# A third projection weight buffer over the sample rows, two buffers for positional rows, and two tiles' rows loaded ahead of the weights

## The chip, the cores and the metric

The kernel runs on one core of a Trainium2 chip. The time is what the device takes for one execution, in microseconds (us), and lower is better. The core has five engines with one instruction stream each: TensorE (PE in the profile, with its weight loads as PEld), VectorE (DVE), ScalarE (ACT), GpSimd (POOL) and SyncE (SP). Each engine works through its own stream in order and meets the others only at semaphores. SP issues the plain transfers (DMA) between the device's memory and the on-chip buffers; POOL issues the gathers of rows by index.

## What is computed

Two layers of a hybrid backbone, with the same weights for two groups of rows: 128 context rows and 512 sample rows, each 1024 wide, in float32. In every layer the rows are normalised and modulated, multiplied by one wide input projection, sent through three kinds of bidirectional scans, projected back, and then through a mixture of single-row experts.

```python
h = x_prompt                                   # 128 rows
for l in range(DEPTH): h, st = layer(h, c_ctx[None, :], zero_st, l)
h = x_sample + _grid_pos_embed(512, 1024)      # 512 rows
for l in range(DEPTH): h, _ = layer(h, c, cached_states[l], l)

def _layer(x, cond, st, ...):
    sh1, sc1, g1, sh2, sc2, g2 = jnp.split(silu(cond) @ w_ada + b_ada, 6)
    u = _ln(x) * (1 + sc1) + sh1
    mix, new_st = _mixer(u, st, w_in, ...)     # starts with u @ w_in, 3136 columns
    x = _ln(ALPHA * x + g1 * mix) * ln1_w + ln1_b
    u = _ln(x) * (1 + sc2) + sh2
    return _ln(ALPHA * x + g2 * _peer(u, ...)) * ln2_w + ln2_b, new_st
```

`_peer` picks 128 of 16384 experts for every row; each expert is one row of `peer_u` (a dot product with the row) and one row of `peer_v` (a weighted sum).

## The kernel before, in words

The 640 rows are five tiles of 128 rows: tile 0 holds the context, tiles 1 to 4 the samples. The work is cut into four rounds `r` (`GROUPS`): round 0 is the context tile in layer 0, round 1 the four sample tiles in layer 0, rounds 2 and 3 the same in layer 1. Each round has three stages, input projection ("ip"), scan ("sc") and the rest of the mixer ("mx"), and all engines meet between stages (`arrive`, `go`).

**The input projection**, which the change is about, first normalises its tiles one after the other (`normed` on DVE: for round 1 the add of the positional rows, L1007; statistics, L1009; normalised rows into `U`, L1016). PE transposes `U` (L1764), and DVE scales and shifts the transposed blocks into `UT` (L1026), for which it needs the two columns `SCF` and `SHF` that SP loads from `modd` (L688, L689) and to which DVE adds one first (L1020). Then PE multiplies by thirteen blocks of columns: a small one (b0, weights `WS`, L1791) and twelve of 256 columns (b1 to b12; L1803 for the first six, L1808 for the last six). The weights of b1 to b12 are 1 MB each and go alternately into two buffers `WB`; `load_w` (L661) is issued by SP when the block that last read the buffer is done, which is two blocks before the one that needs it. DVE and ACT move the results out of PSUM, SP stores them to memory, and beside this run a small convolution and the gates (whose buffer is `Z`).

The rows of a tile are loaded by `load_x` into `X[i % 2]` (L677 from the input, L672 from `xres` in layer 1), and in round 1 the positional rows into `U` itself (L682), the one buffer that later holds the normalised rows. Tile 0 of a round is loaded first, then the columns of `modd`, `WS`, the first two weight blocks and eight small parameters, and only then tile 1; every later tile one tile ahead. In round 1 SP also stores every sum back to `xres` (L702), and the next load into the same `X` waits for that store (`p_xs`).

**Everything is interleaved in one written order** (`ORDER`): ticks of the three stages, the pairs of experts (`e`) of an earlier tile, and the 24 modulation products (`mod`, L1757, 2 MB of `w_ada` each). Every engine walks through this order and issues its part. In round 0 the products stand beside the projection, in rounds 1 to 3 the experts: POOL gathers `peer_u` and `peer_v` rows into a ring of eight slots (L2177, L2186), DVE makes the dot products (L1453), and beside an "ip" stage DVE also sums the values (L1439).

Of the kernel before, what the change touches and what calls it, by code (L numbers as in the profile page):

```python
# [10 lines left out]
ALU = mybir.AluOpType  # L11
# [4 lines left out]
D = 1024  # L16
KC = D // P
DEPTH = 2
TILES = 5
# [34 lines left out]
NBLK = len(BLOCKS)  # L54
# [52 lines left out]
TICK = {}  # L107
# [229 lines left out]
def build(nc, io):  # L337
    x_in, pos_in, c2t, w_ada, b_ada = io["x_in"], io["pos_in"], io["c2t"], io["w_ada"], io["b_ada"]
# [3 lines left out]
    with ctx:  # L342
        def sem(name):
            return ctx.enter_context(nc.semaphore(name))
# [42 lines left out]
        a = Area(ring_base)  # L387
# [56 lines left out]
        R = range(len(GROUPS))  # L444
        p_x = [sem(f"p_x{i}") for i in (0, 1)]
        p_xs = [sem(f"p_xs{i}") for i in (0, 1)]
        p_pos = sem("p_pos")
        p_mod, p_par = sem("p_mod"), sem("p_par")
        n_dve = mk("n_dve", [(["add"] if t in range(1, TILES) else []) + N_DVE for t in range(ALL)])
        n_act = mk("n_act", [["sd"]] * ALL)  # L450
        n_pe = mk("n_pe", [["tr0", "tr1"]] * ALL)
        u_dve = mk("u_dve", [[f"u{k}" for k in range(KC)]] * ALL)
        w_s, w_b = sem("w_s"), [sem(f"w_b{i}") for i in (0, 1)]
        p_pe = mk("p_pe", [in_proj_names(r) for r in R])

        def evict_dve(r):
# [64 lines left out]

        a = Area(base)
        UT = a(KC * 512).rearrange("p (k n) -> p k n", k=KC)
        WB = [a(KC * 256).rearrange("p (k n) -> p k n", k=KC) for _ in (0, 1)]
        WS = a(KC * 64).rearrange("p (k n) -> p k n", k=KC)
        X, U = [a(D) for _ in (0, 1)], a(D)
        SCF, SHF = a(KC), a(KC)
        CI = a(6 * 514).rearrange("p (c n) -> p c n", c=6)
        STG = [a(4 * 260) for _ in range(3)]
        DIRS = a(4 * 2 * DB).rearrange("p (s d w) -> p s d w", s=4, d=2)  # L530
        SMF = a(512, 64)
        Z, ZA = [a(4 * 2 * NDIR) for _ in (0, 1)]
        BROW, COEF, SGN = a(2 * NDIR), a(2 * NDIR), a(2 * NDIR)
        WA2 = a(256, 32)
        BIG_, ALOG = a(8), a(16)
# [85 lines left out]
        def _(sp):  # L621
# [31 lines left out]
            def in_proj(r):  # L653
                l, tiles = GROUPS[r]
                n = len(tiles)
                yield TICK["ip", r, "go"]
                go(sp, "ip", r)
                b = r * NBLK

                def load_w(j):  # L660
                    sp.dma_start(WB[(j - 1) % 2], io["w_in"][l, j - 1].rearrange("p (k n) -> p k n", k=KC)  # L661
                                 ).then_inc(w_b[(j - 1) % 2], 16)

                def load_x(i):
                    t = l * TILES + tiles[i]
                    if i >= 2:
                        sp.wait_ge(n_dve.sem, n_dve.at(t - 2, "xn"))
                        sp.sem_inc(passed, 1)
                    if l:
                        sp.wait_ge(e_st[(t - TILES) % 2], stored(t - TILES))  # L670
                        sp.sem_inc(passed, 1)
                        sp.dma_start(X[i % 2], xres[tiles[i]]).then_inc(p_x[i % 2], 16)  # L672
                    else:
                        if i >= 2:
                            sp.wait_ge(p_xs[i % 2], 16 * (i // 2))
                            sp.sem_inc(passed, 1)
                        sp.dma_start(X[i % 2], x_in[tiles[i]]).then_inc(p_x[i % 2], 16)  # L677
                        if r == 1:
                            if i:
                                sp.wait_ge(n_pe.sem, n_pe.at(t - 1, "tr1"))  # L680
                                sp.sem_inc(passed, 1)
                            sp.dma_start(U, pos_in[tiles[i] - 1]).then_inc(p_pos, 16)  # L682

                load_x(0)
                mod_done(3 if l == 0 else 15)
                with nc.allow_non_contiguous_dma(reason="one value to a partition"):
                    g = min(r % 2, 1)
                    sp.dma_start(SCF, modd[l, g, D:2 * D].rearrange("(k p) -> p k", p=P)).then_inc(p_mod, 16)  # L688
                    sp.dma_start(SHF, modd[l, g, 0:D].rearrange("(k p) -> p k", p=P)).then_inc(p_mod, 16)  # L689
                sp.dma_start(WS, io["w_small"][l].rearrange("p (k n) -> p k n", k=KC)).then_inc(w_s, 16)  # L690
                load_w(1)
                for dst, src in ((ALOG, rows(io["ssd_a_log"][l])), (BROW, rows(io["gbias"][l])), (BIG_, rows(io["mlstm_bi"][l])),
                                 (WA2, io["wa2"][l]), (SGN, rows(io["sgn"])), (COEF, rows(io["coef"])),
                                 (CW, io["conv_w"][l]), (CB_, io["conv_b"][l])):
                    sp.dma_start(dst, src).then_inc(p_par, 16)
                load_w(2)
                for i in range(n):
                    yield TICK["ip", r, f"x{i}"]
                    if r == 1:
                        sp.wait_ge(n_dve.sem, n_dve.at(tiles[i], "add"))  # L700
                        sp.sem_inc(passed, 1)
                        sp.dma_start(xres[tiles[i]], X[i % 2]).then_inc(p_xs[i % 2], 16)  # L702
                    if i + 1 < n:
                        load_x(i + 1)

                for j in range(2, NBLK - 1):
                    yield TICK["ip", r, f"b{j}.0"]
                    sp.wait_ge(p_pe.sem, p_pe.at(r, f"b{j - 1}.{halves(r, j - 1)[-1]}"))
                    sp.sem_inc(passed, 1)
                    load_w(j + 1)  # L710

            def block_stores(r):
                l, tiles = GROUPS[r]
# [264 lines left out]
        def _(ve):  # L978
# [18 lines left out]
            def normed(r):  # L997
                l, tiles = GROUPS[r]
                for i, s in enumerate(tiles):
                    yield TICK["ip", r, f"x{i}"]  # L1000
                    t = l * TILES + s
                    x = X[i % 2]
                    link = linker(ve, n_dve, t)
                    ve.wait_ge(p_x[i % 2], x_loads(r, i))
                    if r == 1:
                        ve.wait_ge(p_pos, 16 * (i + 1))
                        link("add", v_.tensor_tensor(x, x, U, ALU.add))  # L1007
                    for h in (0, 1):
                        link(f"st{h}", v_.bn_stats(ST6[:, 6 * h:6 * h + 6], x[:, 512 * h:512 * h + 512]))  # L1009
                    ve.sem_inc(passed, 1)  # L1010
                    link("mv", v_.bn_aggr(MV, ST6))
                    ve.wait_ge(n_act.sem, n_act.at(t, "sd"))
                    link("rs", v_.reciprocal(RS, SD))
                    if i:
                        ve.wait_ge(n_pe.sem, n_pe.at(t - 1, "tr1"))
                    link("xn", v_.tensor_scalar(U, x, MV[:, 0:1], RS, ALU.subtract, ALU.mult), hold=False)  # L1016
                    if i == 0:
                        ve.wait_ge(p_mod, 32 * (r + 1))
                        p_dve.take(r, "sc1")
                        v_.tensor_scalar(SCF, SCF, 1.0, None, ALU.add).then_inc(p_dve.sem, 1)  # L1020
                        ve.wait_ge(p_dve.sem, p_dve.at(r, "sc1"))
                    link = linker(ve, u_dve, t)
                    for half in (0, 1):
                        ve.wait_ge(n_pe.sem, n_pe.at(t, f"tr{half}"))
                        for k in range(4 * half, 4 * half + 4):
                            link(f"u{k}", v_.tensor_scalar(UT[:, k, i * P:(i + 1) * P],  # L1026
                                                           ps[2 * (i % 2) + half][:, k % 4 * P:(k % 4 + 1) * P],
                                                           SCF[:, k:k + 1], SHF[:, k:k + 1], ALU.mult, ALU.add), hold=False)
# [715 lines left out]
        def _(pe):  # L1744
# [16 lines left out]
            def turn(bank, src, first):  # L1761

                for c in range(4):
                    i = turned(bank[:, c * P:(c + 1) * P], src[:, (first + c) * P:(first + c + 1) * P], ident)  # L1764
                return i

            def in_proj(r):
# [7 lines left out]
                for i, s in enumerate(tiles):  # L1775
                    yield TICK["ip", r, f"x{i}"]
                    t = l * TILES + s
                    if i >= 2:
                        pe.wait_ge(u_dve.sem, u_dve.at(t - 2, "u7"))
                    pe.wait_ge(n_dve.sem, n_dve.at(t, "xn"))  # L1780
                    m = marker(n_pe, t)
                    m("tr0", turn(ps[2 * (i % 2)], U, 0))
                    m("tr1", turn(ps[2 * (i % 2) + 1], U, 4))
                for j, name in enumerate(BLOCKS):
                    for h in halves(r, j):
                        yield TICK["ip", r, f"b{j}.{h}"]
                        if j == 0:
# [3 lines left out]
                                i = mm(ps[6][0:64, 0:n * P], WS[:, k, :], UT[:, k, 0:n * P], start=(k == 0), stop=(k == KC - 1))  # L1791
                            mark("b0.0", i)
                            continue
                        w = WB[(j - 1) % 2]
                        out = ps[2 * ((j - 1) % 2) + h]
                        if h == 0:
                            pe.wait_ge(w_b[(j - 1) % 2], 16 * (6 * r + (j - 1) // 2 + 1))
                        if j >= 3 and h in halves(r, j - 2):
                            by = p_dve if BLOCKS[j - 2] in ("sx0", "sx1", "bc", "gv", "mv") else p_act
                            pe.wait_ge(by.sem, by.at(r, f"e{j - 2}.{h}"))  # L1800
# [520 lines left out]
```

## Time and profile before

| | |
|---|---|
| median of three runs | 4716.02 us (4712.96 to 4717.74) |
| the profiled execution, its own time | 4717.43 us |
| span of that execution in the trace | 4715.6 us |
| PE busy | 3592.0 us, 76% |
| DVE busy | 3127.2 us, 66% |
| POOL busy | 2104.0 us, 45% |
| ACT busy | 1091.2 us, 23% |
| moved by DMA | 1607.93 MB, mean 341 GB/s |

The shares are averages over stages with different limits, so the stage around the change is read by itself. In a row of the timeline the first number is the start, the second how long the group lasted, and in brackets stands how long the engine was idle just before and what released it. "x32" counts instructions (a float32 matmul appears as two). SPq is SP's own issuing of a transfer.

### The profile page before, as it was taken

The numbers are of one execution on the slowest core, as the hardware profiler recorded it, in microseconds if no ns is written. First come the engines' busy times: TensorE is split into PE (matmuls) and PEld (weight loads), VectorE is DVE, ScalarE is ACT, GpSimd is POOL, SyncE is SP. The second block draws the span as 40 slices with busy tenths as digits, with TensorE's granted clock in tenths as the row PEclk, the third lists the DMA queues.
The fourth block names the chain that finished last, engine by engine and source line by source line (L and its number), as shares of the span: only waits on it lengthen the run. The fifth ranks groups of instructions, "written<-read, shape, count | busy, mean of one in ns | idle before, by whom it ended". The sixth has DMA issues, their size and how long they took to land.

```text
span 4715.6 us, 39891 instructions
## 1 busy us (share of the span) xinstructions
PE 3592.0 (76%) x11372; PEld 1868.3 (40%) x11372; DVE 3127.2 (66%) x7065; ACT 1091.2 (23%) x2759; POOL 2104.0 (45%) x1816
## 2 busy tenths in 40 slices
PE   8872978766977877976567598866697797797776
PEld 3430466532432432433444247643243242343222
DVE  1236757776686686685768575876668668668555
ACT  1100233311212212212421223531221222222211
POOL 0101655535444344445756555553534344445443
PEclk9886987888999998998779798778899899999999
DMA  8564886778999999999988978675999999999998
GB/s 298 189 237 175 307 317 220 247 283 338 388 400 420 376 407 421 376 409 391 362 339 329 355 284 307 223 279 213 371 370 414 420 364 414 418 368 415 422 421 351
DMA packets 368478, 1607.93 MB, mean 341 GB/s; under 512 B 48417, under 2 KB 89633, under 8 KB 245377
## 3 DMA queue, kind: packets, MB, share of 16 engines
q0 software_dynamic: 241920, 1342.28, 72.5%
q1 hardware_dynamic: 126240, 262.99, 15.1%
q8 instruction: 91, 1.49, 0.1%
q14 instruction: 131, 1.07, 0.1%
q10 hardware_dynamic: 96, 0.10, 0.0%
HBM read 1568.02 MB, written 37.20 MB: 340 GB/s over the span
## 4 chain that ended last, share of the span: by engine, by line
PE 33%; DVE 26%; DMA 25%; issue 7%; SPq 3%; POOL 3%; ACT 2%; DVEq 0%; ACTq 0%; POOLq 0%
DMA big<-in_experts,big 19%; PE bank L2060 14%; DVE big L1453 8%; PE bank L1808 3%; PE bank L2034 3%; PE bank L1803 3%; PE bank L1757 2%; PE bank L2005 2%; POOL big L2180 2%; DMA big<-in_w_in 2%; DVE big L1439 2%; DVE big L1352 1%; DVE big L1354 1%; DVE big L1351 1%; ACT big L1706 1%
## 5 line engine op out<-in xcount | busy, mean ns | idle before, releaser
L2060 PE MATMUL bank<-big 128*128 128x512 f32 x4416 | 2162.4, 639 | 616.7 <-ACT big L1706 578.9
L1453 DVE CUSTOM_DVE_ANT_0 big<-big 128x1024 f32<-128x1024 f32 x1280 | 1550.9, 1232 | 543.3 <-DMA big<-in_experts,big 488.5
L2180 POOL DMA_INDIRECT big<-in_experts,big x880 | 1015.7, 1154 | 1335.4 <-PE bank L2060 1203.3
L2060 PEld LDWEIGHTS bank<-big 128*128 128x128 f32 x4416 | 862.5, 203 | 1850.4 <-issue 1082.6
L2186 POOL DMA_INDIRECT big<-in_peer_v,big x400 | 495.9, 1240 | 437.0 <-PE bank L2060 200.7
L2177 POOL DMA_INDIRECT big<-in_peer_u,big x400 | 464.7, 1162 | 441.3 <-DVE big L1411 190.7
L1706 ACT ACTIVATE big<-big 128x128 f32<-128x128 f32 x1104 | 389.1, 395 | 825.2 <-DVE big L1424 709.1
L1712 ACT ACTIVATE big<-big 128x2 f32<-128x2 f32 x640 | 130.0, 204 | 1412.8 <-DVE big L1453 1396.2
L1808 PE MATMUL bank<-big 128*128 128x256 f32 x960 | 229.1, 401 | 40.0 <-DMA big<-in_w_in 38.8
L1764 PE MATMUL bank<-big 128*128 128x128 f32 x240 | 46.8, 360 | 263.5 <-DVE big L1016 147.1
L1439 DVE SCALAR_TENSOR_TENSOR big<-big 128x1024 f32<-128x1024 f32 x173 | 222.8, 1288 | 10.1 <-DVE big L1439 1.5
L1803 PE MATMUL bank<-big 128*128 128x128 f32 (+1 forms) x768 | 216.4, 442 | 8.4 <-DMA big<-in_w_in 8.4
L1808 PEld LDWEIGHTS bank<-big 128*128 128x128 f32 x960 | 192.3, 202 | 76.3 <-DMA big<-in_w_in 42.9
L1424 DVE TENSOR_TENSOR big<-big 128x2 f32<-128x2 f32 x640 | 103.5, 162 | 166.8 <-ACT big L1712 130.6
L1757 PE MATMUL bank<-big 128*2 128x512 f32 x384 | 174.1, 608 | 17.1 <-DMA big<-in_b_ada 9.7
L2034 PEld LDWEIGHTS bank<-big 128*128 128x128 f32 x1280 | 157.7, 200 | 23.0 <-issue 17.2
L2034 PE MATMUL bank<-big 128*128 128x128 f32 x1280 | 158.8, 283 | 3.7 <-DVE big L1366 3.7
L1803 PEld LDWEIGHTS bank<-big 128*128 128x128 f32 x768 | 119.4, 197 | 104.6 <-issue 95.7
L2005 PE MATMUL bank<-big 128*128 128x512 f32 x320 | 149.9, 616 | 3.9 <-DVE big L1313 3.9
L1764 PEld LDWEIGHTS bank<-big 128*128 128x128 f32 x240 | 38.8, 187 | 283.4 <-DVE big L1016 115.9
L995 DVE TENSOR_TENSOR big<-bank,big 2x512 f32<-2x512 f32 x24 | 16.3, 680 | 198.9 <-PE bank L1757 193.5
L1712 ACT ACT_TABLE_LOAD x109 | 139.8, 1283 | 13.6 <-SPq L404 10.5
(245 smaller groups left out, 3166.3 us busy)
## 6 DMA issues: line engine op xcount, KB each, us to landing
big<-in_w_ada SPq DMA_DIRECT2D x24, 2048.0 KB
big<-in_w_in SPq DMA_DIRECT2D x48, 1024.0 KB, 8.8
big<-modd SPq DMA_DIRECT2D x34, 512.0 KB, 21.6
big<-in_w_out SPq DMA_DIRECT2D x16, 1024.0 KB, 17.6
big<-in_peer_wq SPq DMA_DIRECT2D x16, 1024.0 KB, 26.9
big<-in_experts,big POOLq DMA_INDIRECT x880, 10.7
y_d<-big SPq DMA_DIRECT2D x20, 512.0 KB, 7.0
big<-y_d SPq DMA_DIRECT2D x20, 512.0 KB, 11.1
```

The source lines that it names most:

```text
L1439: v_.scalar_tensor_tensor(ACC, v, w, ACC, ALU.mult, ALU.add).then_inc(e_vd, 1)
L1453: v_.tensor_tensor_reduce(ring[:, j, 0:D], ring[:, j, 0:D], EU[it % 2], 1.0, 0.0, ALU.mult, ALU.add, DOT[:, n % 16:n % 16 + 1]).then_inc(e ...
L1706: a_.activation(DG[:, q % DIAGS * P:(q % DIAGS + 1) * P], ident, ACT.Copy, scale=AW[:, N % 16:N % 16 + 1]).then_inc(e_dg, 1)
L1712: a_.activation(AG[:, c], DOT[:, c], ACT.Gelu).then_inc(e_ge, 1)
L1757: i = mm(ps[4 + u % 2][0:2, :], CS2[:, 2 * k:2 * k + 2], WA[u % 3][:, 512 * k:512 * k + 512], start=(k == 0), stop=(k == KC - 1))
L1803: i = mm(out[:, 0:n * P], w[:, k, h * P:(h + 1) * P], UT[:, k, 0:n * P], start=(k == 0), stop=(k == KC - 1))
L1808: i = mm(out[:, 256 * (q % 2):256 * (q % 2) + 256], UT[:, k, q * P:(q + 1) * P], w[:, k, :], start=(k == 0), stop=(k == KC - 1))
L2034: i = mm(ps[2 + h // 4][:, h % 4 * P:(h % 4 + 1) * P], wq[h // 2][:, k, h % 2 * P:(h % 2 + 1) * P], U2T[:, k * P:(k + 1) * P], start=(k == ...
L2060: i = mm(ps[4 + h][:, :], DG[:, q % DIAGS * P:(q % DIAGS + 1) * P], ring[:, n % RING, D + 512 * h:D + 512 * h + 512], start=first, stop=last)
L2177: g_.indirect_dma_start(ring[:, n % RING, 0:D], None, io["peer_u"], offset(N)).then_inc(e_gat[n % RING], 16)
L2180: g_.indirect_dma_start(ring[:, n % RING, :], None, io["experts"], offset(N)).then_inc(e_gat[n % RING], 16)
L2186: g_.indirect_dma_start(ring[:, j, D:2 * D], None, io["peer_v"], offset(N)).then_inc(e_gatv[j], 16)
```

## The change

Four edits, all in the input projection. The two `X` tiles now lie side by side and their 2048 columns are also the third weight buffer, so three weight blocks can be in flight; the third block (`load_w(3)`) waits until the last tile has been normalised and, in round 1, until the last two stores of the sums have landed. From there on `load_w` is issued three blocks before the one that needs it. The positional (and normalised) rows get a second buffer, which lies in `Z`. And the first two tiles of a round are loaded ahead of the columns and the weights, the later ones two tiles ahead. No matmul, vector operation or byte of transfer is added or removed.

```diff
-        p_pos = sem("p_pos")
+        p_pos = [sem(f"p_pos{i}") for i in (0, 1)]
-        w_s, w_b = sem("w_s"), [sem(f"w_b{i}") for i in (0, 1)]
+        w_s, w_b = sem("w_s"), [sem(f"w_b{i}") for i in range(3)]
-        WB = [a(KC * 256).rearrange("p (k n) -> p k n", k=KC) for _ in (0, 1)]
+        WB = [a(KC * 256) for _ in (0, 1)]
         WS = a(KC * 64).rearrange("p (k n) -> p k n", k=KC)
-        X, U = [a(D) for _ in (0, 1)], a(D)
+        XX = a(2 * D)
+        X = [XX[:, 0:D], XX[:, D:2 * D]]
+        WB = [w.rearrange("p (k n) -> p k n", k=KC) for w in (*WB, XX)]
+        U0 = a(D)
...
+        U = [U0, Z[:, 0:D]]
...
                 def load_w(j):
-                    sp.dma_start(WB[(j - 1) % 2], io["w_in"][l, j - 1].rearrange("p (k n) -> p k n", k=KC)
-                                 ).then_inc(w_b[(j - 1) % 2], 16)
+                    sp.dma_start(WB[(j - 1) % 3], io["w_in"][l, j - 1].rearrange("p (k n) -> p k n", k=KC)
+                                 ).then_inc(w_b[(j - 1) % 3], 16)
...
                         if r == 1:
-                            if i:
-                                sp.wait_ge(n_pe.sem, n_pe.at(t - 1, "tr1"))
+                            if i >= 2:
+                                sp.wait_ge(n_pe.sem, n_pe.at(t - 2, "tr1"))
                                 sp.sem_inc(passed, 1)
-                            sp.dma_start(U, pos_in[tiles[i] - 1]).then_inc(p_pos, 16)
-
-                load_x(0)
+                            sp.dma_start(U[i % 2], pos_in[tiles[i] - 1]).then_inc(p_pos[i % 2], 16)
+
+                for i in range(min(n, 2)):
+                    load_x(i)
                 mod_done(3 if l == 0 else 15)
...
-                    if i + 1 < n:
-                        load_x(i + 1)
-
-                for j in range(2, NBLK - 1):
+                    if i + 2 < n:
+                        load_x(i + 2)
+
+                yield TICK["ip", r, "b1.0"]
+                sp.wait_ge(n_dve.sem, n_dve.at(l * TILES + tiles[-1], "xn"))
+                sp.sem_inc(passed, 1)
+                if r == 1:
+                    for i in (0, 1):
+                        sp.wait_ge(p_xs[i], 32)
+                        sp.sem_inc(passed, 1)
+                load_w(3)
+                for j in range(2, NBLK - 2):
                     yield TICK["ip", r, f"b{j}.0"]
                     sp.wait_ge(p_pe.sem, p_pe.at(r, f"b{j - 1}.{halves(r, j - 1)[-1]}"))
                     sp.sem_inc(passed, 1)
-                    load_w(j + 1)
+                    load_w(j + 2)
```

DVE and PE use `U[i % 2]` and wait for the transposes of two tiles before instead of one, and PE takes `WB[(j - 1) % 3]`.

What SP issues at the start of round 1 is shown in three pieces. Before, from the first rows of the round up to the first weight block and from its second block on (big is the on-chip memory, in_x_in the input rows, in_pos_in the positional rows, modd the two columns, in_w_in a weight block; in brackets the semaphores waited for):

```order
L677 DMA big<-in_x_in 128x1024 [waits met2]
L682 DMA big<-in_pos_in 128x1024
L688 DMA big<-modd 128x8x1 [waits m_out0,m_out1,m_out2]
L689 DMA big<-modd 128x8x1
L690 DMA big<-in_w_small 128x512
L661 DMA big<-in_w_in 128x2048
...
L702 DMA xres<-big 128x1024 [waits n_dve]
L677 DMA big<-in_x_in 128x1024
L682 DMA big<-in_pos_in 128x1024 [waits n_pe]
L702 DMA xres<-big 128x1024 [waits n_dve]
L677 DMA big<-in_x_in 128x1024 [waits n_dve,p_xs0]
```

The same place on SP after the change:

```order
L681 DMA big<-in_x_in 128x1024 [waits met2]
L686 DMA big<-in_pos_in 128x1024
L681 DMA big<-in_x_in 128x1024
L686 DMA big<-in_pos_in 128x1024
L693 DMA big<-modd 128x8x1 [waits m_out0,m_out1,m_out2]
...
L707 DMA xres<-big 128x1024 [waits n_dve]
L681 DMA big<-in_x_in 128x1024 [waits n_dve,p_xs0]
L686 DMA big<-in_pos_in 128x1024 [waits n_pe]
L707 DMA xres<-big 128x1024 [waits n_dve]
L681 DMA big<-in_x_in 128x1024 [waits n_dve,p_xs1]
```

The second pair of row loads has moved from behind the weights to ahead of the columns, and the third pair to directly behind the first store, whose landing (p_xs0) SP now waits for there.

On SP in round 0, between the second weight block and the seventh, a weight block stands one place earlier, ahead of the second load of `w_ada` (before, then after):

```order
L661 DMA big<-in_w_in 128x2048
L632 DMA big<-in_w_ada 128x8x512 [waits m_pe,m_dve]
L634 DMA big<-in_b_ada 2x512
L632 DMA big<-in_w_ada 128x8x512 [waits m_pe,m_dve]
L634 DMA big<-in_b_ada 2x512
L661 DMA big<-in_w_in 128x2048 [waits p_pe] x2
```

```order
L665 DMA big<-in_w_in 128x2048
L636 DMA big<-in_w_ada 128x8x512 [waits m_pe,m_dve]
L638 DMA big<-in_b_ada 2x512
L665 DMA big<-in_w_in 128x2048 [waits n_dve]
L636 DMA big<-in_w_ada 128x8x512 [waits m_pe,m_dve]
L638 DMA big<-in_b_ada 2x512
L665 DMA big<-in_w_in 128x2048 [waits p_pe] x2
```

That one row, which waits for the last tile's normalised rows, is the third block; every weight load behind it stands where it stood and waits for the same block of PE, but brings the block after the one that it brought before. PE, DVE, ACT and POOL keep their order.

## Rows read from the trace of the kernel before

**Rows 1.** The page: DMA's busy share in 40 slices of the span, in tenths.
```profile
DMA  8564886778999999999988978675999999999998
```

**Rows 2.** Who waited for line L661 (us, times), all rounds.
```profile
  PE bank L1808: 38.8, 11
...
  PE bank L1803: 8.4, 2
```

**Rows 3.** Timeline of PE, round 0, blocks b7, b9, b10 and b11.
```profile
111.39 3.73 PE L1808 MATMUL bank<-big 128*128 128x256 f32 x16 [2.39 <-DMA big<-in_w_in]
...
130.68 5.41 PE L1808 MATMUL bank<-big 128*128 128x256 f32 x16 [4.86 <-DMA big<-in_w_in]
...
144.27 3.70 PE L1808 MATMUL bank<-big 128*128 128x256 f32 x16 [1.21 <-DVE big L1075]
150.54 5.41 PE L1808 MATMUL bank<-big 128*128 128x256 f32 x16 [2.57 <-DMA big<-in_w_in]
```

**Rows 4.** Timeline of SP, the start of round 1.
```profile
410.74 0.43 SPq L682 DMA_DIRECT2D big<-in_pos_in  x1
...
415.04 9.32 SPq L690 DMA_DIRECT2D big<-in_w_small  x1
...
430.61 0.63 SPq L677 DMA_DIRECT2D big<-in_x_in  x1
431.36 1.44 SPq L682 DMA_DIRECT2D big<-in_pos_in  x1
```

**Rows 5.** Timeline of DVE, the start of round 1.
```profile
418.19 1.23 DVE L1007 TENSOR_TENSOR big<-big 128x1024 f32<-128x1024 f32 x1 [7.61 <-DMA big<-in_pos_in]
...
429.97 0.17 DVE L1020 TENSOR_SCALAR big<-big 128x8 f32<-128x8 f32 x1 [7.28 <-DMA big<-modd]
...
446.74 1.23 DVE L1007 TENSOR_TENSOR big<-big 128x1024 f32<-128x1024 f32 x1 [11.63 <-DMA big<-in_pos_in]
...
457.28 1.22 DVE L1007 TENSOR_TENSOR big<-big 128x1024 f32<-128x1024 f32 x1
...
470.99 1.23 DVE L1007 TENSOR_TENSOR big<-big 128x1024 f32<-128x1024 f32 x1 [2.96 <-DMA big<-in_pos_in]
```

**Rows 6.** Busy time by stretch: length, five engines, PE clock, DMA share, GB/s.
```profile
2280.00:2290.00 10.00, 6.20 (x16) 4.68 (x16) 4.59 (x10) 3.50 (x6) 7.87 (x8) 0.66 1.03 415
...
560.00:670.00 110.00, 96.35 (x409) 77.03 (x408) 80.40 (x118) 40.34 (x54) 75.29 (x56) 0.95 0.99 381
...
410.00:444.00 34.00, 1.97 (x8) 1.57 (x8) 9.10 (x22) 1.58 (x2) 14.02 (x14) 0.50 0.96 355
```

**Rows 7.** DMA issues, 395 to 720 us: size, median us to landing.
```profile
big<-in_pos_in SPq DMA_DIRECT2D x4, 512.0 KB, 7.2
xres<-big SPq DMA_DIRECT2D x4, 512.0 KB, 6.0
```

**Rows 8.** Timeline of PE, round 1, blocks b7, b8 and b9.
```profile
578.29 14.03 PE L1808 MATMUL bank<-big 128*128 128x256 f32 x64
...
600.61 16.46 PE L1808 MATMUL bank<-big 128*128 128x256 f32 x64 [7.84 <-DMA big<-in_w_in]
620.31 19.99 PE L1808 MATMUL bank<-big 128*128 128x256 f32 x91 [3.25 <-DMA big<-in_w_in]
```

**Rows 9.** Timeline of DVE, the end of round 2's projection.
```profile
2289.32 0.42 DVE L1075 COPY big<-bank 128x256 f32<-128x256 f32 x1 [5.41 <-PE bank L1808]
...
2303.47 1.22 DVE L1453 CUSTOM_DVE_ANT_0 big<-big 128x1024 f32<-128x1024 f32 x1
...
2320.88 0.16 DVE L1424 TENSOR_TENSOR big<-big 128x2 f32<-128x2 f32 x1 [16.18 <-SPq L404]
```

**Rows 10.** Timeline of PE, round 2, blocks b11 and b12.
```profile
2304.70 9.08 PE L1808 MATMUL bank<-big 128*128 128x256 f32 x32 [3.32 <-DMA big<-in_w_in]
```

**Rows 11.** Timeline of DVE, round 3, second tile's first operation.
```profile
2700.20 1.42 DVE L1009 BATCH_NORM_STATS2 big<-big 128x6 f32<-128x512 f32 x2 [7.47 <-DMA big<-xres]
```

**Rows 12.** Timeline of PE, round 3, from block b8 on.
```profile
2846.21 72.11 PE L1808 MATMUL bank<-big 128*128 128x256 f32 x320 [4.32 <-DMA big<-in_w_in]
```

More of the change, by code:

```diff
@@ L1005, in normed @@
                     if r == 1:
-                        ve.wait_ge(p_pos, 16 * (i + 1))
-                        link("add", v_.tensor_tensor(x, x, U, ALU.add))
+                        ve.wait_ge(p_pos[i % 2], 16 * (i // 2 + 1))
+                        link("add", v_.tensor_tensor(x, x, U[i % 2], ALU.add))
                     for h in (0, 1):
@@ L1013, in normed @@
                     link("rs", v_.reciprocal(RS, SD))
-                    if i:
-                        ve.wait_ge(n_pe.sem, n_pe.at(t - 1, "tr1"))
-                    link("xn", v_.tensor_scalar(U, x, MV[:, 0:1], RS, ALU.subtract, ALU.mult), hold=False)
+                    if i >= 2:
+                        ve.wait_ge(n_pe.sem, n_pe.at(t - 2, "tr1"))
+                    link("xn", v_.tensor_scalar(U[i % 2], x, MV[:, 0:1], RS, ALU.subtract, ALU.mult), hold=False)
                     if i == 0:
@@ L1781, in in_proj @@
                     m = marker(n_pe, t)
-                    m("tr0", turn(ps[2 * (i % 2)], U, 0))
-                    m("tr1", turn(ps[2 * (i % 2) + 1], U, 4))
+                    m("tr0", turn(ps[2 * (i % 2)], U[i % 2], 0))
+                    m("tr1", turn(ps[2 * (i % 2) + 1], U[i % 2], 4))
                 for j, name in enumerate(BLOCKS):
@@ L1793, in in_proj @@
                             continue
-                        w = WB[(j - 1) % 2]
+                        w = WB[(j - 1) % 3]
                         out = ps[2 * ((j - 1) % 2) + h]
                         if h == 0:
-                            pe.wait_ge(w_b[(j - 1) % 2], 16 * (6 * r + (j - 1) // 2 + 1))
+                            pe.wait_ge(w_b[(j - 1) % 3], 16 * (4 * r + (j - 1) // 3 + 1))
                         if j >= 3 and h in halves(r, j - 2):
```

## The prediction

> **What bounds the kernel now.** I read the page first: DMA is busy for nine tenths or more in many slices of the span (117.9 us each), also in those of round 2's input projection (the 19th and 20th), but less in those of round 0's (the first two: 8, 5), round 1's (the 4th to 6th: 4, 8, 8) and round 3's (the 23rd to 25th: 9, 7, 8) [rows 1]. A stage with DMA below full and engines that wait is limited by the order in which transfers arrive. So I asked next who waits for the line that loads the weight blocks: PE alone, 38.8 + 8.4 = 47.2 us in 13 waits, in all four rounds [rows 2]. The timelines of PE, SP and DVE in each projection then say where the waits lie and what else stands still. In round 0 PE waits 2.39, 4.86 and 2.57 us for weights [rows 3], together 9.8. In round 1 it waits 7.84 and 3.25, together 11.1 [rows 8]; in round 3 once, 4.32 [rows 12]; the remaining 22.0 us, 7 waits, are round 2's. At the start of round 1 DVE waits for the second and the fourth tile's rows, 11.63 and 2.96 us, and before that 7.28 us for the two columns [rows 5]; at the start of round 3 it waits 7.47 us for the second tile [rows 11]. During these waits PE has nothing to multiply, since all tiles must be transposed before b0. Every engine works in one written order and all meet at the end of each stage, so what a projection saves on its last-ending engine moves everything behind it forward, as long as the next stage doesn't wait for something that has kept its place.
>
> **Part 1, the third weight buffer.** It issues no instruction more; each load brings the block after the one that it brought, so each block is asked for one block of PE earlier: 14.03 us in round 1 and 3, some 3.7 us (with a modulation product often between) in rounds 0 and 2 [rows 3, 8].
> - Round 0: 9.8 us of waits. After the second and the third wait the block itself also takes 5.41 instead of 3.73 us [rows 3], which is 2 x 1.68 = 3.4 more if PE runs on. The wait of 1.21 for DVE's copy of b8 stays, since DVE does that copy behind its part of the modulation product. Bounds 9.8 and 13.2; I take **12**.
> - Round 1: 11.1 us of waits, and the first block after them takes 16.46 instead of 14.03 [rows 8], 2.4 more: 13.5 at most. But DMA is busy for 0.99 of the 110 us from 560 to 670 [rows 6], and the weights and the gathers share it: part of what PE gains comes back as a later gather. DVE has room there, 80.40 busy of 110, and PE ends the stage. Bounds 4 and 13.5; I take **11**.
> - Round 2: the waits sum to 22.0, but DMA is full (1.03 of 2280 to 2290, 415 GB/s) [rows 6] and DVE, not PE, paces the middle of the stage. What can be had is at the end. DVE waits 5.41 for b8, and after its last dot product, at 2304.70, it waits 16.18 for the meeting at 2320.88 [rows 9]. PE's last two blocks end at 2304.70 + 9.08 = 2313.78 [rows 10]; the 7.1 us from there to 2320.88 are eviction, store and meeting and stay. So 16.18 - 7.1 = 9.1, and with DVE's 5.41 at most 14.5 us. Nothing, if the full DMA brings the last block as late as before. I take **8**, a little over the middle, because gathers are issued up to eight rows ahead and the weights needed at the end can pass them.
> - Round 3: 4.32, and a slower first block after it, at most as in round 1, 2.4. Bounds 4.3 and 6.7; I take **6**.
>
> **Part 2, the rows.** In round 1 DVE's idle time for rows is 11.63 + 2.96 = 14.6 us [rows 5]. Of that three things are to be paid.
> - The second pair of row loads, 1 MB, now stands ahead of the columns, for which DVE waits already. Where DMA moves 355 GB/s [rows 6], 1 MB takes 3.0 us; the first pair, beside the first gathers, took from 410.74 to 418.19, 7.5 us [rows 4, 5]. The columns come later by something between; I take 4, nearer to the rate than to the first pair, whose time has a transfer's latency in it. SP's issue of `WS`, held up for 9.32 us as it is [rows 4], moves with it and so do the first two weight blocks; b1 needs these only behind all four tiles and b0, so that costs nothing.
> - The third pair is issued behind the landing of the first store. Columns at 434, store issued then, landed 6.0 later, loads landed 7.2 after that [rows 7]: 447 to 448 in a quiet queue, up to 454 in a full one (the second pair took from 430.61 to 446.74 behind 2 MB of weights [rows 4, 5]). DVE was free for tile 1 at 446.74 - 11.63 = 435.1, 5.1 us after the columns, and needs 457.28 - 446.74 = 10.5 a tile [rows 5], so it wants these rows at 434 + 5.1 + 10.5 = 449.6. A wait between 0 and 4.5; I take 1.5.
> - Behind SP's waits for the stores stand only the next store, the next row loads and the third block, which is wanted two blocks (28 us) after b1 begins. Costs nothing; without that cover, 6.0 us for each landing.
> Together 14.6 - 4 - 1.5 = **9**, bounds 0 and 14.6.
>
> Round 3 has no positional rows and no stores: 0.5 MB ahead of the columns, half of the above, 2 us, against 7.47 [rows 11]; the later rows have landed before DVE wants them, also now. **5.5**, bounds 0 and 7.5. Rounds 0 and 2 have one tile; nothing changes. The second `U` buffer alone gives nothing: DVE waits for the transposes of the same tile anyhow before it goes on.
>
> A rule of the Trainium skill speaks against the 4 us (DMA: Bandwidth & Descriptors, section Queues, rings and completion order). It says that each DMA engine takes the queues that have work in turn, a packet at a time. SP's 1 MB would then travel at half the rate beside POOL's gathers, which at 355 GB/s is 5.9 us; the start of round 1 would give 7 instead of 9 and the forecast would be some 2 us later. The first pair's 7.5 us [rows 4, 5] is nearer to this than to 3.0, but no row of this trace separates latency from rate.
>
> **Sum.** 12 + 11 + 8 + 6 + 9 + 5.5 = 51.5 us. The profiled execution took 4717.4, so 4665.9 by it; the median of the runs is 1.4 lower, 4716.0, which gives **4664.5**. The lower ends sum to 9.8 + 4 + 0 + 4.3 + 0 + 0 = 18, the upper ends to 13.2 + 13.5 + 14.5 + 6.7 + 14.6 + 7.5 = 70: 4698 and 4646.
>
> **Rivals.**
> - *The transfers bind* (chance 0.22). Earlier weight blocks push the gathers back by as much, and in rounds 1 and 2 DVE's dot products, which stand in the fixed order ahead of its evictions, take over the waits. For it: 0.99 and 1.03 of DMA [rows 6]. Against it: DVE's idle time in both stages, and PE as the last to end. Without the terms 11 and 8: 32.5 us, 4683.5. The skill's turn-taking, cited above, is what would make a weight block delay gathers one for one.
> - *Given back in the next stage* (0.08). The scans begin with loads behind the meeting, and the gathers that were pushed back must still be made there; round 0's gain would wait for `w_ada`. The saving is then under 9 us, about 4712. Against it: in the slices behind the projections DMA isn't full in rounds 0, 1 and 3 [rows 1].
> - *Slower* (0.06). Round 1 to 3 load 36 blocks beside gathers. 1 MB takes 2.75 us at 381 GB/s [rows 6]. If each block delayed a gather on the chain that ends last, with nothing hidden, that is 99 us against the 51.5: 4763. It decides only from (51.5 + 9.4) / 2.75 = 22 blocks on. Against it: the bytes are the same, and a block that comes early displaces a gather only once.
> - *The forecast* (0.64): 4664.5, its own range 4648 to 4680.
>
> A measurement of this kernel tells about 0.2%, 9.4 us, from no change. Faster by more than that are the forecast and the first rival, 0.86; within it the second, 0.08; slower the third, 0.06. The range for 8 in 10 reaches over the first rival: 4646 to 4694.
>
> **What would show it.** Right: PE has no wait for a weight block in rounds 0, 1 and 3, b9 of round 0 takes 3.7 us again; DVE starts tile 1 of round 1 near 439 and b0 starts some 9 us earlier against the stage's start; the columns land about 4 us later. In round 2 PE still waits for weights in the middle, but the meeting comes about 8 us earlier. Wrong: DVE waits for gathers where it waited for nothing (first rival), waits on la_d or w_ada behind the meeting grow (second), or the columns land over 10 us later, which would undo part 2.

## The result, and the profile after

The changed kernel took 4665.7 us (median of four runs, 4652.9 to 4667.6) beside 4714.8 for the kernel before in the same session: ratio 0.9889, 95% interval 0.9871 to 0.9908. The forecast was 4664.5 us, between 4646 and 4694. Twice more, beside other kernels, it had medians of 4652.6 (ratio 0.9869, 0.9851 to 0.9887) and 4656.6 (0.9877, 0.9862 to 0.9892). So it is faster by 49 to 64 us, 1.0 to 1.4%; single runs of it lie between 4644 and 4668, wider than the 9.4 us that the prediction took for the limit of a measurement.

The page of the changed kernel, to be held against [rows 1]:

```profile
span 4665.8 us, 39890 instructions
...
DMA  8565976869999999999998987785999999999998
```

Who waited for the line that loads the weights (us, times), as in [rows 2]:

```profile
  PE bank L1821: 3.8, 3
...
  PE bank L1816: 2.0, 1
```

Of 47.2 us in 13 waits, 5.8 us in four are left, all in round 2. (In the third trace of the changed kernel, e12 below, they are five and 13.4 us: a block that waits 6.03 us for DVE here waited 6.34 for its weights there.) The timeline of PE in round 0, to be held against [rows 3], then the first matmul of the scan:

```profile
108.47 3.63 PE L1821 MATMUL bank<-big 128*128 128x256 f32 x16
...
119.17 7.10 PE L1821 MATMUL bank<-big 128*128 128x256 f32 x32
...
134.44 7.17 PE L1821 MATMUL bank<-big 128*128 128x256 f32 x32 [1.21 <-DVE big L1088]
...
157.25 0.80 PE L1877 MATMUL bank<-big 128*128 128x128 f32 x2 [5.00 <-DMA big<-la_d]
```

b8 and b9 run together in 7.10 us, b10 and b11 in 7.17; the wait of 1.21 for DVE's copy of b8 stands as predicted. The start of round 1, SP:

```profile
394.48 0.34 SPq L681 DMA_DIRECT2D big<-in_x_in  x1
...
395.81 0.71 SPq L686 DMA_DIRECT2D big<-in_pos_in  x1
...
417.69 0.35 SPq L707 DMA_DIRECT2D xres<-big  x1
427.62 0.33 SPq L681 DMA_DIRECT2D big<-in_x_in  x1
```

and DVE, to be held against [rows 5]:

```profile
401.96 1.23 DVE L1020 TENSOR_TENSOR big<-big 128x1024 f32<-128x1024 f32 x1 [7.25 <-DMA big<-in_pos_in]
...
416.45 0.17 DVE L1033 TENSOR_SCALAR big<-big 128x8 f32<-128x8 f32 x1 [10.00 <-DMA big<-modd]
...
421.51 1.22 DVE L1020 TENSOR_TENSOR big<-big 128x1024 f32<-128x1024 f32 x1
...
435.35 1.23 DVE L1020 TENSOR_TENSOR big<-big 128x1024 f32<-128x1024 f32 x1 [3.23 <-DMA big<-in_pos_in]
...
446.02 1.22 DVE L1020 TENSOR_TENSOR big<-big 128x1024 f32<-128x1024 f32 x1
```

The four additions are the four tiles. The second no longer waits (11.63 before), nor does the fourth (2.96); the columns cost 10.00 instead of 7.28, and the third tile 3.23 where it had cost nothing, because SP asks for its rows 9.9 us after it issued the first store. PE's second half of rounds 1 and 3, to be held against [rows 8, 12]:

```profile
567.98 69.50 PE L1821 MATMUL bank<-big 128*128 128x256 f32 x320
...
643.79 0.79 PE L1877 MATMUL bank<-big 128*128 128x128 f32 x2 [6.32 <-DMA big<-la_d]
```

```profile
2792.08 69.50 PE L1821 MATMUL bank<-big 128*128 128x256 f32 x320
```

Five blocks of 13.9 us without a gap in each. In round 2 (to be held against [rows 10]) PE waits for DVE and, a little, for weights. Its idle time from the last block to the first matmul of the scan is 12.47 us (8.94 before); some 7.1 us of it, in both kernels, pass before the meeting:

```profile
2247.71 6.61 PE L1821 MATMUL bank<-big 128*128 128x256 f32 x16 [6.03 <-DVE big L1086]
2254.89 3.73 PE L1821 MATMUL bank<-big 128*128 128x256 f32 x16 [0.57 <-DMA big<-in_w_in]
2260.25 3.73 PE L1821 MATMUL bank<-big 128*128 128x256 f32 x16 [1.62 <-DMA big<-in_w_in]
2265.58 3.73 PE L1821 MATMUL bank<-big 128*128 128x256 f32 x16 [1.60 <-DMA big<-in_w_in]
2281.79 0.80 PE L1877 MATMUL bank<-big 128*128 128x128 f32 x2 [12.47 <-DMA big<-la_d]
```

**Where the time came from.** Each projection can be cut at three marks: SP's first load of rows, PE's first matmul of b0, and SP's first load of `la_d`, which stands directly behind the meeting. The trace of before has them at b0 55.48 and meeting 169.73 (round 0); 410.35, 479.53, 680.55 (round 1); 2177.74 and 2320.77 (round 2); 2663.32, 2726.66, 2922.70 (round 3). The table gives by how much each piece is shorter than there, in each kernel's own profiled execution; the last column is the stretch from round 2's meeting to round 3's first load, which no edit touches.

| us shorter than before | r0, b0 to meeting | r1, rows to b0 | r1, b0 to meeting | r2, rows to meeting | r3, rows to b0 | r3, b0 to meeting | between r2 and r3 |
|---|---|---|---|---|---|---|---|
| predicted | 12 | 9 | 11 | 8 | 5.5 | 6 | 0 |
| changed kernel | 14.0 | 9.1 | 13.6 | 7.8 | 6.0 | 6.0 | 0.3 |
| again (e4) | 14.0 | 8.4 | 13.9 | 8.6 | 0.9 | 7.1 | -0.4 |
| again (e12) | 14.0 | 9.0 | 13.6 | 8.2 | 6.0 | 7.1 | -1.4 |
| weights only (e1) | 14.0 | -0.4 | 13.2 | 8.5 | -0.8 | 6.0 | 0.4 |
| rows only (e2) | -0.2 | 8.2 | -3.5 | 0.3 | 1.8 | 2.3 | -1.7 |
| third buffer in r1, r3 (e3) | -4.8 | 9.0 | 13.5 | -0.2 | 0.7 | 7.1 | -1.2 |
| columns early (e5) | 14.0 | 6.8 | 14.0 | 13.1 | 7.1 | 6.0 | -7.9 |
| columns early again (e11) | 14.0 | 5.5 | 13.7 | 13.2 | 9.0 | 6.0 | -6.7 |
| columns between (e6) | 14.0 | 9.0 | 12.9 | 5.7 | 5.6 | 7.1 | -2.1 |
| second U only (e7) | -4.8 | -0.6 | -1.9 | -0.8 | 1.4 | 3.8 | -2.6 |
| columns early, rest as before (e8) | -2.0 | 0.8 | -3.1 | 9.7 | 4.4 | 1.2 | -1.8 |
| four tiles (e9) | 14.0 | 12.3 | 12.3 | 8.1 | 3.1 | 6.0 | -3.1 |
| four tiles, columns early (e10) | 13.9 | 14.2 | 12.8 | 13.0 | 11.7 | 6.0 | -6.1 |

The six pieces of the changed kernel sum to 56.5, 52.9 and 57.9 us in its three traces, while their spans are 49.8, 56.8 and 73.0 shorter. The rest, -7, +4 and +15 us, lies in stretches that the change doesn't touch. The longest of them, from round 1's meeting to round 2's first load, took 1497.2 us before and 1499.2, 1492.9 and 1490.7 in these three traces; over all the traces of this document it lies between 1487.6 and 1501.8, whatever the kernel.

### The profile page after: what moved, and what is told of

Same layout as the page of the kernel before. It is cut to its first block, busy times and chain, and to the rows that moved or that the text cites. A ratio compares the mean times of both kernels' runs of the same rounds, so it can differ in the third digit from the quotient of the medians.

```text
span 4665.8 us, 39890 instructions
## 1 busy us (share of the span) xinstructions
PE 3574.5 (77%) x11372; PEld 1858.7 (40%) x11372; DVE 3125.3 (67%) x7065; ACT 1091.3 (23%) x2759; POOL 2090.5 (45%) x1816
## 4 chain that ended last, share of the span: by engine, by line
PE 35%; DVE 26%; DMA 24%; issue 7%; POOL 3%; ACT 2%; SPq 1%; DVEq 0%; ACTq 0%; POOLq 0%
DMA big<-in_experts,big 19%; PE bank L2073 13%; DVE big L1466 8%; PE bank L1821 4%; PE bank L2047 3%; PE bank L1816 3%; PE bank L2018 3%; PE bank L1770 3%; POOL big L2193 2%; DVE big L1452 2%; DVE big L1365 1%; DVE big L1367 1%; DVE big L1364 1%; DMA big<-in_gnorm_w 1%; DMA big<-modd 1%
## 5 line engine op out<-in xcount | busy, mean ns | idle before, releaser
L2193 POOL DMA_INDIRECT big<-in_experts,big x880 | 1001.5, 1138 | 1352.4 <-PE bank L2073 1229.3
L1821 PE MATMUL bank<-big 128*128 128x256 f32 x960 | 215.7, 385 | 11.0 <-DVE big L1086 6.0
L1725 ACT ACT_TABLE_LOAD x109 | 139.8, 1283 | 13.1 <-SPq L404 10.6
## 6 DMA issues: line engine op xcount, KB each, us to landing
big<-in_w_out SPq DMA_DIRECT2D x16, 1024.0 KB, 17.6
```

The costliest lines, as they stand in the source:

```text
L1821: i = mm(out[:, 256 * (q % 2):256 * (q % 2) + 256], UT[:, k, q * P:(q + 1) * P], w[:, k, :], start=(k == 0), stop=(k == KC - 1))
L2193: g_.indirect_dma_start(ring[:, n % RING, :], None, io["experts"], offset(N)).then_inc(e_gat[n % RING], 16)
```

## The experiments

**Weights alone (e1) and rows alone (e2).** Both start from the changed kernel. e1 takes the rows' part back:

```diff
-        U = [U0, Z[:, 0:D]]
+        U = [U0, U0]
-                for i in range(min(n, 2)):
-                    load_x(i)
+                load_x(0)
-                    if i + 2 < n:
-                        load_x(i + 2)
+                    if i + 1 < n:
+                        load_x(i + 1)
```

> Only the third weight buffer; one U buffer, and rows loaded one tile ahead behind the weights, as before. By the theory of the forecast the parts add up, each where its wait stood: the weights are worth what the changed kernel's trace gives them, about 14 us in round 0, 13.5 in round 1, 4 to 8 in round 2 and 6 in round 3, 34 to 42 us in all less what is given back behind round 3: about 4677, and DVE still waits about 11.6 and 3 us for positional rows at the start of round 1. Rival (the rows carry it: weights that come early only push gathers back in rounds 1 to 3, and the projection starts as late as before): about 14 us, 4701.

4672.8 us, ratio 0.9909 (0.9894 to 0.9924), 44.1 us under the kernel before. The four pieces with weights are as long as in the changed kernel, to 0.4 us, and the two starts are no shorter than before, with DVE waiting 12.09 and 3.19 us for positional rows in round 1. The rival fell.

e2 takes the third buffer back:

```diff
-                    sp.dma_start(WB[(j - 1) % 3], ...).then_inc(w_b[(j - 1) % 3], 16)
+                    sp.dma_start(WB[(j - 1) % 2], ...).then_inc(w_b[(j - 1) % 2], 16)
-                load_w(3)
-                for j in range(2, NBLK - 2):
+                for j in range(2, NBLK - 1):
...
-                    load_w(j + 2)
+                    load_w(j + 1)
```

> Only the early row loads and the second U buffer; two weight buffers as before. Forecast's theory: 9 us at the start of round 1 and 6 at that of round 3, 15 us: about 4700, with all 13 waits for weights still there, 47 us in total. Rival (the projection's start is not on the chain, because the weight blocks then are just waited for longer): 4 us or less, and the waits for weights grow by about what the rows save.

4705.2 us, ratio 0.9968 (0.9953 to 0.9982): the median is 11.7 us under, the interval says 8 to 22. Round 1's start came as expected, 8.2 us; round 3's gave 1.8 instead of 6, because DVE waited 14.02 us for the columns there. The waits for weights sum to 47.9 as before (40.2 + 7.7), so the rows' saving was not turned into longer waits. Of round 1's 8.2 us, 3.5 went within the blocks. PE's timeline there:

```profile
590.30 16.65 PE L1813 MATMUL bank<-big 128*128 128x256 f32 x64 [7.94 <-DMA big<-in_w_in]
610.01 15.29 PE L1813 MATMUL bank<-big 128*128 128x256 f32 x56 [3.07 <-DMA big<-in_w_in]
```

Busy time and clock behind the second wait, as in [rows 6], in this kernel and then in the one before:

```profile
610.00:620.00 10.00, 9.99 (x33) 8.30 (x34) 7.49 (x12) 0.00 (x0) 8.17 (x7) 0.70 1.00 358
620.00:630.00 10.00, 10.00 (x48) 8.73 (x47) 5.75 (x9) 6.25 (x8) 6.44 (x6) 1.00 0.86 279
```

```profile
620.00:630.00 10.00, 9.69 (x45) 8.48 (x46) 7.91 (x14) 2.40 (x4) 8.28 (x6) 1.00 1.01 373
```

After the short wait of 3.07 us PE's mean granted clock was 0.70 of 2.4 GHz for 10 us and then 1.00, and the last four blocks took 58.6 us. A mean of 0.70 between the levels 1.2 and 2.4 GHz is about 6 us at the lower one, which costs 3 us (an estimate from this row). In the trace of before the wait of 3.25 us in the same place [rows 8] was followed by 1.00, and the four blocks took 55.7. That is most of the 3.5. 44.1 + 11.7 = 55.8 us for the parts, 49 to 64 for the whole: they add up within the spread.

**Rounds 0 and 2 with two buffers (e3).**

```diff
-                    sp.dma_start(WB[(j - 1) % 3], ...).then_inc(w_b[(j - 1) % 3], 16)
+                    m = 3 if r % 2 else 2
+                    sp.dma_start(WB[(j - 1) % m], ...).then_inc(w_b[(j - 1) % m], 16)
```

> The changed kernel with the third buffer only in rounds 1 and 3; rounds 0 and 2 take turns with two, the rows stay early. It says what rounds 0 and 2 hold. Forecast's theory: slower than the changed kernel by 14 us for round 0 and 8 for round 2, 22 in all: about 4687. Rival (round 2 is bound by its transfers and gives back in the scan what its meeting gains): slower by 14 to 16 only, about 4680.

4681.0 us, ratio 0.9925 (0.9909 to 0.9941), 28.4 over the changed kernel beside it; by the two intervals the distance lies between 10 and 42 us, so the medians don't tell 22 from the rival's 14 to 16. The table does: round 2 lost its 8 and got nothing back before round 3 (-1.2), so the rival fell, but round 0 took 4.8 us longer than even in the kernel before. Its waits for weights:

```profile
112.34 5.31 PE L1826 MATMUL bank<-big 128*128 128x256 f32 x16 [2.81 <-DMA big<-in_w_in]
133.41 6.70 PE L1826 MATMUL bank<-big 128*128 128x256 f32 x16 [5.07 <-DMA big<-in_w_in]
...
155.84 5.41 PE L1826 MATMUL bank<-big 128*128 128x256 f32 x16 [3.84 <-DMA big<-in_w_in]
```

The waits are 11.7 instead of 9.8 us, and the blocks behind them take 5.31, 6.70 and 5.41 us instead of 3.73, 5.41 and 5.41 [rows 3]: 1.9 and 2.9 us, together the 4.8. Nothing in round 0 differs between this kernel and the one before except where its buffers lie, so with two buffers one execution differs from another by this much. Over the traces with two buffers in round 0 (before, e2, e3, e7, e8) this piece is up to 4.8 us longer than in the first; over all those with three it is the same to 0.1 us.

**The changed kernel again (e4, e12).**

> The changed kernel once more, for how far single executions of it lie apart, and for whether the 7 us that its trace loses against the one of before behind round 3 come back. If they are chance, the distance between the traces behind round 3 is another one here and the median lies between 4653 and 4668; if they belong to the change, about 7 us are lost in the same tiles again.

> The changed kernel beside the three, as their measure: 4650 to 4668. Its stages' starts should again lie 14 (round 0), 8 to 9 (start of round 1), 13 to 14 (weights of round 1), 8 (round 2 to the meeting) and 6 (weights of round 3) us earlier than in the trace of before, and round 3's start 1 or 6, by how long the columns take there.

4652.6 and 4656.6 us. Behind round 3 the three traces go from 56.7, 59.9 and 66.2 us ahead at its meeting to 49.8, 56.8 and 73.0 at the end, so the first loss of 7 us does not belong to the change. The pieces came as e12 expected, but for round 3's weights (7.1 instead of 6). Round 3's start has two lengths, 6.0, 6.0 and 0.9: in e4 DVE waits longer for the columns (10.22 in the first trace):

```profile
2642.18 0.17 DVE L1033 TENSOR_SCALAR big<-big 128x8 f32<-128x8 f32 x1 [14.55 <-DMA big<-modd]
```

**The columns (e5, e11, e6, e8).** e5 and e11 load them once, at the end of round 0's mx stage; e8 does the same to the kernel before; e6 only puts them ahead of the second tile. (The columns of rounds 1 to 3 are 24 pairs, not the 48 of e5's expectation.)

```diff
+        SCFS, SHFS = [keep(KC) for _ in GROUPS], [keep(KC) for _ in GROUPS]
...
+                if r == 0:
+                    for q in (1, 2, 3):
+                        load_columns(q)
                 yield TICK["mx", r, "met"]
```

> The changed kernel, but the two modd columns of rounds 1 to 3 are loaded once at the end of round 0's mx stage, where SP and DMA stand idle, into 48 kept pairs of columns, and no longer at the start of each round. In the changed kernel's trace DVE waits 10.0 us for them in round 1, and 14.5 in round 2 in the trace of before. If the columns (1024 four-byte pieces each, behind which SP's queue stalls for 9 to 10 us) are what holds the start of a projection, the starts of rounds 1, 2 and 3 get 7 to 14 us shorter each, 25 to 30 in all: about 4625. Rival: the queue is full of gathers and weights there, and the small weights WS or the second tile's rows take the columns' place: 10 us or less.

> Early columns alone once more, beside the others on one chip: the traces differed by 9 and 16 us in its favour, the medians not at all. If the wait has only moved (to the store's landing in round 1, to gathers in round 2), it lies within 5 us of the changed kernel measured beside it; if it is worth what the traces say, 9 us or more below.

4653.2 and 4654.8 us, ratios 0.9868 (0.9852 to 0.9884) and 0.9863 (0.9844 to 0.9883): no difference from the changed kernel (4656.6 beside e11). The expectation of 4625 was wrong. The 10 and 14 us of waiting are gone, and nothing is won, nor lost where the columns are loaded now: from round 0's meeting to round 1's first load e5 and e11 take 236.0 and 239.2 us, the changed kernel 236.8 to 239.1. In round 1 the wait moved to the third tile (DVE), since the first store took from 407.84 to some 430 to land (SP):

```profile
436.93 1.23 DVE L1027 TENSOR_TENSOR big<-big 128x1024 f32<-128x1024 f32 x1 [14.60 <-DMA big<-in_pos_in]
```

```profile
407.84 1.62 SPq L711 DMA_DIRECT2D xres<-big  x1
430.16 0.33 SPq L688 DMA_DIRECT2D big<-in_x_in  x1
```

In round 2 the meeting does come 5 us earlier than in the changed kernel, but the last column of the table takes 7 to 8 us back, so that by round 3 nothing of the extra 5 is left. Part of it goes in the scan, the rest behind it: from round 2's first load to the first matmul of the output projection (L2005 before) e5, e11 and e10 are 9.9, 6.8 and 8.8 us shorter than before, of 13 at the meeting; the changed kernel's three traces are 6.0, 9.0 and 7.5 shorter, of 8.

> The changed kernel with the second tile's rows issued behind the two columns instead of ahead of them (rounds 1 and 3). It prices the displacement that the prediction put at 4 us in round 1. Forecast's theory: DVE's wait for the columns falls from 10.0 to about 7 us, the rows come later by SP's stall behind the columns, and the two nearly cancel: within 3 us of the changed kernel. Rival (the rows' place ahead of the columns is what part 2 is worth): DVE waits 5 us or more for the second tile, and round 1's start loses that.

4655.4 us, ratio 0.9866 (0.9848 to 0.9884). Round 1's start is 9.0 us shorter in either order; DVE waits 7.43 us for the columns instead of 10.00, and 6.11 instead of 3.23 for the third tile's rows. The second tile's rows, behind the columns, still come in time, so the rival fell.

> The kernel before with the columns loaded early as in the run above and nothing else. If columns and rows are one queue in which whatever stands first delays the rest, this gives round 1's start most of what the early rows give (SP asks for the second tile about 10 us earlier, because it no longer stalls behind the columns), and round 2 and 3 their starts as well: 20 to 30 us, about 4690. Rival: without early rows DVE waits for the second tile whatever the columns do: round 1 gains nothing, 10 to 14 us in all, from round 2.

4711.1 us, ratio 0.9993 (0.9979 to 1.0008): no gain. Round 1's start gains 0.8 us, for DVE then waits 17.6 us for rows. The rival was right there. Round 2's meeting came 9.7 us earlier and 7.9 of it were left at round 3, about what the third buffer gives in the same place; the median is 4.9 us under the kernel before, within the noise.

**The second U buffer alone (e7)** is e2 with the loads one tile ahead again.

> Only the second U buffer: positional rows alternate, loads stay one tile ahead and behind the weights, two weight buffers. Forecast's theory: nothing, within 2 us of the kernel before. Rival: SP waited 4.4 us twice for transposes before it asked for positional rows, so the fourth tile's wait of 2.96 us and some more goes away: 3 to 5 us in round 1's start, which the profile can show and the time can't.

4714.8 us, ratio 0.9993 (0.9980 to 1.0005), and round 1's start as before: nothing, as predicted. Since e7 also has the changed kernel's placement of the buffers, the placement alone is worth nothing either.

**No wait for a store's landing (e9, e10).** The third and fourth tile's rows go into the second weight buffer, and the second and third weight blocks wait for the last tile and the stores instead:

```diff
+        X += [XW[:, 0:D], XW[:, D:2 * D]]
...
-                        sp.dma_start(X[i % 2], x_in[tiles[i]]).then_inc(p_x[i % 2], 16)
+                        sp.dma_start(X[i], x_in[tiles[i]]).then_inc(p_x[i], 16)
...
+                if n > 1:
+                    load_w(2)
                 load_w(3)
```

> The changed kernel, but the third and fourth tile's rows go into the second weight buffer, so no row load waits for the landing of a store; the second and third weight blocks wait for the last tile and the stores instead. In the changed kernel's trace SP waited 10 us for the first store of round 1 to land and DVE then 3.2 us for the third tile. Theory: the landing of the store is what is late next, but is worth only DVE's 3.2 us there: 3 us, within 5 us of the changed kernel. Rival: the second weight block, now asked for some 35 us later, is late for b2 and costs PE 5 us or more in rounds 1 and 3.

4657.1 us, ratio 0.9871 (0.9855 to 0.9887), as the changed kernel. Round 1's start is 12.3 us shorter, 3.2 more than the changed kernel's 9.1, which is the wait of 3.23 in its trace, and DVE waits there for no tile's rows but the first's. The rival fell: PE doesn't wait for the second block, and its only wait for weights in rounds 1 and 3 is one of 0.81 us.

> The same with the columns loaded early. With early columns alone DVE got to the third tile of round 1 about 9 us sooner and then waited 14.6 us for its rows, because the first store took 22 us to land. Theory: columns and landing form one chain, each hid behind the other; with both gone round 1's start is 10 to 14 us shorter than the changed kernel's: a median 10 us under it at least, about 4645. Rival: DMA is full at the start of round 1, the rows come no sooner whoever asks for them, and round 1's start stays within 3 us of the changed kernel's.

4649.4 us, ratio 0.9850 (0.9835 to 0.9865), against 0.9877 (0.9862 to 0.9892) for the changed kernel in the same session: 7 us lower, the intervals overlapping at their ends. Round 1's start is 14.2 us shorter than before, not the 19 or more expected: the third tile's rows are now asked for at 403.85 and still come late. Both the expectation (10 to 14 us better than the changed kernel) and the rival (within 3) missed the 5.1 that it gained there.

```profile
428.59 1.23 DVE L1024 TENSOR_TENSOR big<-big 128x1024 f32<-128x1024 f32 x1 [7.14 <-DMA big<-in_pos_in]
```

It is the lowest median of all, though not clearly apart from the changed kernel.

## Why the prediction was right

The forecast, that the projections are short of early transfers and not of bandwidth and that each saving moves the rest forward, held: all six terms were found at their places, 52.9 to 57.9 us against 51.5, five of them in every trace and round 3's start in two of three. That the first median came within 1.2 us of the forecast is luck: in its trace the pieces sum to 5 us more than the forecast and 7 us were lost elsewhere, and the same kernel had a median of 4652.6 in another session.

- *Round 0, 12:* 14.0. Both parts of the upper bound, 13.2, came, the waits (9.8) and the slow blocks (3.4). The 0.8 over it is that blocks without a gap overlap at their ends: b8 and b9 take 7.10 together, against 3.63 and 3.73 for single blocks. The kernel before varies here and the changed one doesn't.
- *Weights in round 1, 11:* 13.6 to 13.9. Nothing came back as later gathers, although DMA was at 0.99 in the middle; the cautious deduction was wrong. From b0 to the meeting as a whole DMA's share was 0.87 at 323 GB/s before and 0.92 at 349 after: the stage had room, which the middle alone hid. The first rival, that the transfers bind, fell with it.
- *Weights in round 2, 8:* 7.8 to 8.6 at the meeting, with 16 of the 22 us of waits removed in the first trace. Of these, 0.8 to 1.3 lie before b0, where e2 has them too, so the third buffer holds 6.9 to 7.3. As reasoned, DVE's 5.41 us for b8 is gone and the meeting still follows PE's last block by 7.1 us. PE then waited 3.5 us longer for `la_d`, but by round 3 nothing was missing (0.3, -0.4, -1.4). e5, e10 and e11 show that a further 5 us in the same place are given back, which is the second rival's mechanism; it began beyond this change's gain. What holds the scan there stays open.
- *Weights in round 3, 6:* 6.0, 7.1 and 7.1, a little over the bound of 6.7.
- *Start of round 1, 9:* 9.1, 8.4 and 9.0, from parts that were off on both sides. The columns came 416.45 - 394.48 = 22.0 us after SP's first load, 19.6 before: 2.4 later, not 4. The third tile cost 3.2, not 1.5, since a store's landing took 9.9 us there, not 6.0. 14.6 - 2.4 - 3.2 = 9.0. The two misses cancelled, which is luck.
- *Start of round 3, 5.5:* 6.0 or 0.9, by whether DVE waits about 10 or about 14.5 us for the columns. The other kernels with early rows and unmoved columns had 5.6 (e6), 3.1 (e9), 1.8 (e2) and 0.7 (e3): the term was found whole in three of seven traces. Its size a single trace could not give.

For the 1 MB ahead of the columns the rate alone, 3.0 us, was the better price: the columns came 2.4 us later in the changed kernel, and in e6, with the second tile's rows behind them again, DVE waits 2.6 us less for them. The 5.9 us, an estimate that followed from the Trainium skill (DMA: Bandwidth & Descriptors, section Queues, rings and completion order: queues served in turn), is not what these traces show. They don't refute the turn-taking: from 394 to 400 us the transfers moved only 255 GB/s, so the engines weren't yet full when SP's rows began, and no run separates that.

The slower rival asked for 22 or more of 36 blocks each to delay a gather; in e1, with all blocks early, all four pieces with weights kept their gain. The time's spread was underrated: single runs of one kernel in one session lie up to 25 us apart, those of the changed kernel 15 to 20, so "about 0.2%" holds for medians of several runs only. What stays open is why the stretches outside the projections differ by up to 15 us between traces of one kernel, and why round 3's columns take 10 or 14.5 us.

## What to carry to other kernels

Where an engine waits for a block of weights although the transfers of the whole stage have room (a busy share of 0.99 in its middle was no sign against it here), one more buffer is worth the waits plus the slow restarts behind them, and the buffer can be storage that is dead by then; take the sum wait by wait, stage by stage. A wait at the start of a stage is rarely alone: taking the columns away laid bare the store's landing, and with both gone the rows themselves were late, so look at what is queued next before pricing it at its full length. And mark the stages' starts and ends in both traces: pieces of 5 us that the total can't tell from chance can be seen there. Take more than one trace for it: most pieces of the changed kernel agreed within 1.1 us, but round 3's start differed by 5 us, and so did round 0 between traces with two buffers.

## What was not expected of the hardware

- PE's restart after a wait of about 3 us is not always alike. In round 1 the mean granted clock of the next 10 us was 1.00 after a wait of 3.25 us (before) and 0.70 after one of 3.07 (e2), which is 2.9 us in four blocks. In round 3 the five blocks behind the one wait take 69.50 us without it, 69.60 after 1.94 us (e7), 71.28 after 2.86 (e8), 71.17 after 2.93 (e2) and 72.11 after 4.32 (before).
- A store of 512 KB took 9.9 us from its issue to the load that waited for it, and 22.3 us in e5, where it was issued 9 us earlier in the stage (14.0 us after the first load instead of 23.2): asking earlier brought it no sooner.
- The columns, 4 KB each in four-byte pieces, came to be used 22 to 31 us after the first load of the stage in the changed kernel. Where they were gone, DVE waited for rows instead: 14.6 us in round 1 and 8.8 in round 3 (e5).
